# A decoder layer on eight cores: three value projections moved ahead of the gate projections, and the steps that follow them

## The chip, the cores and the metric

The kernel runs as one program on the 8 NeuronCores of a Trainium2 chip. Each core computes 128 of the 1024 output rows and reads all weights itself; no core waits for another. The time is the device time of one execution in microseconds (us), which is that of the slowest core.

## The reference

One layer of a hybrid decoder, depth 1, width 1024, 1024 tokens, in float32:

```python
h = rmsnorm(x) * (1 + scale) + shift          # shift, scale, gate = W_ada silu(c) + b_ada
cb, cc, cx, cz, q, k, v, az, qi, ki, wi = split(h @ w_in)
conv = cb * causal_dwconv3(cc * cx)
score = sum_h wi_h * relu(qi_h . layernorm(ki))          # causal; the 256 best keys of each query
attn = softmax(q . k / 8 - slope_h * dist, over those keys) @ v
y = group_rmsnorm(concat(conv, attn)) * g * silu(concat(cz, az))
out = rmsnorm(x + gate * (y @ w_out)) * final_gain
```

## The kernel before

Each float32 operand of a product is held as a high part (rounded by ScalarE, `slab_high`, L559) and a low part (the rest, subtracted by GpSimd, `slab_low`, L462), and a product is three matmuls: high by high, high by low, low by high. The order of work of each engine is written out by hand, and semaphores join the five programs.

**Weights.** The list `STREAM` names slabs of 512 KB. The SyncE queue issues them in that order (`load`, L384) into a ring of six slots. A slab may be issued when the slab six places ahead of it has been used: a multiplied one by its last matmul (`w_used`), a gate slab (`g0` to `g7`) once it has been added into `gate_part`. By places, the slots of `az0` to `az3` pass to `cz2`, `cz3`, `cb0`, `cb1`; those of `cz0`, `cz1` to `cb2`, `cb3`; of `cz2`, `cz3` to `g0`, `g1`; of `cb0`, `cb1` to `g2`, `g3`; of `cb2`, `cb3` to `q0`, `q1`; of `g0`, `g1` to `q2`, `q3`. `cz0` and `cz1` take the slots of `qi3` and `k3`. `k2` and the value weights `wv` have tiles of their own.

**TensorE (PE).** After the index scores it makes value 0, keys 3, the attention gate `az`, values 1 and 2, the conv gate `cz`, value 3, `cb`, values 4 to 6, `q` and value 7. Each of these is a block of 24 matmuls of 512 columns (values at L1243, projections at L1179 to L1181), keys 3 two of them. A value is made for 128 tokens into a bank of PSUM: values 0 and 1 go into the two halves of `ps_m`, values 2 to 7 into `ps_l`. `az` goes into the half of value 0 and `cz` into that of value 1, so each first waits until DVE has made the value's low part (`v_low`). `values(t)` itself waits for `k_low` at t = 4 and for `v_low` at t of 6 and 7. Then come the conv products (`conv_half`, L1313), the transposes of the scaled queries (`turn_heads`, L1217), the logits (L1294) and the eight heads' softmax and output, in a pipeline with DVE and ScalarE.

**VectorE (DVE).** `value_low` (L902) is the subtraction for a value. The index scores are done when DVE begins `bisect`, 32 steps, each of one pass over 1024 scores (L923) and two small operations that wait for each other, which find the 256th score of each row. The dict `between` puts other operations after some steps: low parts of keys (L861, two operations for one `keys_low`) and of values, and the gates (`gate_z`, L907). Behind the search come the count (L942), the equals (L944), two scans over the equals (L945, L946), two passes that mark the chosen (L948, L949) and one that writes the mask (L951, `selected`). `queries_scaled` (L915, two operations) reads q out of PSUM, after `w_used` of `q3`. `gate_slab_added` (L958) adds a gate slab. `turned_low` (L868) makes the low part of the turned queries, and `mask` (L988) takes the logits of a head.

**ScalarE (ACT).** Between the slabs' high parts it makes the high parts of keys (L597) and values (`value_high`, L649), each as soon as PE has finished, the tanh of the gates (L653), the scaled gate slabs `g1` to `g3` (L674), and the copy of `cb` (L682). It takes them in written order.

**GpSimd (POOL).** Low parts in stream order, the addition of `g1` to `g3` (L505), the low parts of `q0` to `q3`, then `own_joined` (L511), for which the first conv product waits.

Of the kernel before, what the change touches and what calls it, by code (L numbers as in the profile page):

```python
# [70 lines left out]
def build(nc, xt, xo, vecs, w_ki, w_ada, w_v, w_k2, stream, gate_bias, fgain_in, out):  # L71
    with ExitStack() as ctx:
# [254 lines left out]
        def bank_of_k(c):  # L327
            return ps_p[:] if c % 2 else in_halves(ps_l[:, 1, :])
# [212 lines left out]
        def _(act):  # L541
# [15 lines left out]
            def slab_high(name):  # L557
                act.wait_ge(*loaded(name))
                A.activation(part(ring_hi, name), part(ring_raw, name), ACT.Copy).then_inc(w_high, 1)  # L559
# [34 lines left out]
            def keys_high(c):  # L594
                act.wait_ge(w_used, USED[f"k{c}"] + 1)
                for e in range(2):
                    A.activation(key_view(c, e, True), bank_of_k(c)[rows_of(e), :, :], ACT.Copy).then_inc(k_high, 1)  # L597
# [47 lines left out]
            def value_high(t):  # L645
                act.wait_ge(v_mm, t + 1)
                if t == 0:
                    act.wait_ge(rel_added, HEADS)
                A.activation(v_s[:, t, :, 0:HD], groups(bank_of_v(t)), ACT.Copy).then_inc(v_high, 1)  # L649

            def gate_tanh(j, last):
                act.wait_ge(w_used, USED[last] + 1)
                A.activation(z_gate[:, j, :], ps_m[:, j, :], ACT.Tanh, scale=0.5).then_inc(z_tanh, 1)  # L653

            value_high(0)
            slab_high("cz0")
            slab_high("cz1")
            keys_high(3)
            slab_high("cz2")
            slab_high("cz3")  # L660
            gate_tanh(0, "az3")
            value_high(1)
            slab_high("cb0")
            slab_high("cb1")
            value_high(2)
            slab_high("cb2")
            slab_high("cb3")
            gate_tanh(1, "cz3")
            value_high(3)

            def gate_slab_scaled(k):

                act.wait_ge(*loaded(f"g{k}"))
                A.activation(part(ring_raw, f"g{k}"), part(ring_raw, f"g{k}"), ACT.Copy,  # L674
                             scale=silu_c[:, 2, k:k + 1]).then_inc(gate_scaled, 1)

            act.wait_ge(w_used, USED["k3"] + 1)
            act.wait_ge(*loaded("g0"))
            A.activation(gate_part, part(ring_raw, "g0", k=2, n=HALF), ACT.Copy, scale=silu_c[:, 2, 0:1]).then_inc(gate_added, 1)
            gate_slab_scaled(1)  # L680
            act.wait_ge(w_used, USED["cb3"] + 1)
            A.activation(c_b[:], ps_p[:, 0, :], ACT.Copy).then_inc(cb_copied, 1)  # L682
            gate_slab_scaled(2)
            gate_slab_scaled(3)
            value_high(4)
            slab_high("q0")
            slab_high("q1")
            value_high(5)
# [98 lines left out]
        def _(dve):  # L787
# [76 lines left out]
            def turned_low(dst, src, high, done):  # L864
                for half in range(2):
                    dve.wait_ge(high, half + 1)
                    two = slice(2 * half, 2 * half + 2)
                    V.tensor_tensor(dst[:, two, :, 1, :], two_pairs(src, half), dst[:, two, :, 0, :].bitcast(F32),  # L868
                                    ALU.subtract).then_inc(done, 1)
# [30 lines left out]
            def value_low(t):  # L900
                dve.wait_ge(v_high, t + 1)
                V.tensor_tensor(v_s[:, t, :, HD:P], groups(bank_of_v(t)), v_s[:, t, :, 0:HD].bitcast(F32),  # L902
                                ALU.subtract).then_inc(v_low, 1)
# [6 lines left out]
            def queries_scaled():  # L910

                dve.wait_ge(w_used, USED["q3"] + 1)
                for half in range(2):
                    four = slice(4 * half, 4 * half + 4)
                    V.tensor_tensor(doubled(q_raw[:, half, :]),  # L915
                                    groups(ps_p[:, 1, :])[:, four, :].unsqueeze(2).to_broadcast([P, 4, 2, HD]),
                                    head_scale[:, four].unsqueeze(2).unsqueeze(3).to_broadcast([P, 4, 2, HD]),
                                    ALU.mult).then_inc(q_scaled, 1)
# [3 lines left out]
            def bisect(i):  # L922
# [4 lines left out]
                link(V.tensor_scalar(cand[:], cand[:], miss[:, 0:1], bits[:, i:i + 1], ALU.bitwise_xor, ALU.bitwise_xor))  # L927


            between = {0: [(keys_low, 1)], 5: [(value_low, 0)], 8: [(keys_low, 2)], 12: [(keys_low, 3)], 14: [(gate_z, 0)],  # L930
                       16: [(value_low, 1)], 18: [(value_low, 2)], 21: [(gate_z, 1)], 24: [(value_low, 3)],
                       29: [(value_low, 4)]}
            for i in range(BITS + 1):
                bisect(i)
                for step, *of in between.get(i, []):
# [8 lines left out]
            link(V.tensor_scalar(equal, score2, level[:, 0:1], None, ALU.is_equal))  # L944
            link(V.tensor_tensor_scan(rank[:, 0], equal[:, 0], equal[:, 0], 0.0, ALU.add, ALU.max))  # L945
            link(V.tensor_tensor_scan(rank[:, 1], equal[:, 1], equal[:, 1], rank[:, 0, HALF - 1:], ALU.add, ALU.max))  # L946
            value_low(5)
            link(V.scalar_tensor_tensor(equal, rank, cnt[:, 1:2], equal, ALU.is_le, ALU.mult))  # L948
            link(V.scalar_tensor_tensor(rank, score2, level[:, 0:1], equal, ALU.is_le, ALU.subtract))  # L949
            value_low(6)  # L950
            V.scalar_tensor_tensor(score2, rank, NEG, neg_dist, ALU.mult, ALU.add).then_inc(selected, 1)  # L951
            queries_scaled()

            def gate_slab_added(k):

                dve.wait_ge(*loaded(f"g{k}"))
                dve.wait_ge(gate_added, k)
                V.scalar_tensor_tensor(gate_part, part(ring_raw, f"g{k}", k=2, n=HALF), silu_c[:, 2, k:k + 1], gate_part,  # L958
                                       ALU.mult, ALU.add).then_inc(gate_added, 1)

            gate_slab_added(4)
            gate_slab_added(5)
            value_low(7)
            dve.wait_ge(selected, 1)

            def conv_gate():
# [16 lines left out]
            def mask(h):  # L983

                dve.wait_ge(logits_done, h + 1)
                if h >= 2:
                    dve.wait_ge(p_turned, 2 * h - 2)
                V.tensor_tensor_reduce(logit[:, h % 2, :], ps_l[:, 0, :], score[:], -SLOPE[h], 3e38, ALU.add, ALU.min,  # L988
                                       neg_max[:, h:h + 1]).then_inc(masked, 1)
# [43 lines left out]
                                           ALU.subtract).then_inc(y_low, 1)  # L1033

            turned_low(q2, ps_m, q_high, q_low)
            mask(0)
            mask(1)
            gate_slab_added(6)
            for h in range(HEADS):
# [52 lines left out]
        def _(pe):  # L1092
# [71 lines left out]
            def keys_half(c, half):  # L1164
                if half == 0:
                    pe.wait_ge(w_low, SPLIT[f"k{c}"] + 1)
                for kt in range(KT):
                    last = keys(c, kt, half)
                if half == 1:
                    last.then_inc(w_used, 1)  # L1170
# [43 lines left out]
            def turn_heads(src, half, done):  # L1214

                for h in range(4):
                    last = T.transpose(ps_m[:, half, h * P:(h + 1) * P], src[:, half, h * P:(h + 1) * P], ident[:])  # L1217
                last.then_inc(done, 1)
# [44 lines left out]
            def values(t):  # L1263
                value_passes(t, 0, 3 * KT)
# [3 lines left out]
            pe.wait_ge(k_low, 4)  # L1268
            keys_half(3, 0)
            keys_half(3, 1)  # L1270
            pe.wait_ge(v_low, 1)
            project("az", ps_m[:, 0, :])
            values(1)
            values(2)
            pe.wait_ge(v_low, 2)
            project("cz", ps_m[:, 1, :])
            values(3)
            pe.wait_ge(k_low, HEADS)
            project("cb", ps_p[:, 0, :])
            values(4)  # L1280
            values(5)
            values(6)
            project("q", ps_p[:, 1, :])
# [16 lines left out]
            def conv_half(t, a):  # L1300
                if a == 0:
                    if t == 0:
                        pe.wait_ge(own_joined, 2)
                        pe.wait_ge(cb_copied, 1)
                    elif t == 1:
                        pe.wait_ge(q_scaled, 2)
                    else:
                        pe.wait_ge(conv_copied, t - 1)
                name = ("cc", "cx")[a] + str(t)
                pe.wait_ge(*loaded(name))  # L1310
                dst, whole = bank_of_conv(t)[:, a, :], part(ring_raw, name, k=KT, n=P)
                for kt in range(KT):
                    last = T.matmul(dst, whole[:, kt, :], own_h[kt // 4][:, kt % 4, :], start=(kt == 0), stop=(kt == KT - 1))  # L1313
                last.then_inc(w_used, 1)

            conv_half(0, 0)
            conv_half(0, 1)
            pe.wait_ge(z_done, 2)
            pe.wait_ge(q_scaled, 2)
            for half in range(2):  # L1320
                turn_heads(q_raw, half, q_turned)
            conv_half(1, 0)
            pe.wait_ge(v_low, NT)
            logits(0)
# [165 lines left out]
```

## Time and profile before

| | |
|---|---|
| median of 3 runs | 272.01 us (271.35 to 273.27) |
| the profiled execution | 273.33 us |
| its span, first to last instruction, slowest core (2) | 271.5 us |
| spans of cores 0 to 7 | 266.7, 269.4, 271.5, 271.3, 268.6, 265.6, 256.9, 260.2 us |
| mean granted TensorE clock of cores 0 to 7 | 0.870, 0.866, 0.866, 0.861, 0.872, 0.873, 0.946, 0.925 |
| busy, core 2 | PE 235.8, DVE 195.6, ACT 134.0, POOL 134.4 us |

Times of rows are microseconds from the start of the core's span. A granted clock of 1.00 is TensorE's level of 2.4 GHz, one of 0.50 is that of 1.2 GHz. Busy PE counts the modelled ends of pipelined matmuls, so a new matmul can start before the one before it ends.

### The profile page before, as it was taken

Reading aid. Unit: us, or ns where it says so; the run is one execution under the profiler, and the core shown is the slowest. Engines: PE = TensorE matmul, PEld = TensorE weight load, DVE = VectorE, ACT = ScalarE, POOL = GpSimd, SP = SyncE. Lnnn points to the kernel's source line nnn. Section 1 sums busy time; section 2 is a strip of 40 time slices with the busy share of each in tenths; the row PEclk is TensorE's granted clock in tenths of the full one; section 3 lists DMA queues with packets and bytes.
Section 4 is the critical chain, followed back from the end, with each engine's and each line's share of the span. In section 5 each row is a group of like instructions: output and inputs, shape, how many; then the busy total and the mean of one; then the engine's idle time right before and its main releaser. Section 6 shows DMA issues by size and latency. Waiting matters only on the chain.

```text
span 271.5 us, 3031 instructions; the slowest of 8 cores (256.9 to 271.5 us)
## 1 busy us (share of the span) xinstructions
PE 235.8 (87%) x1059; PEld 191.3 (70%) x1059; DVE 195.6 (72%) x332; ACT 134.0 (49%) x189; POOL 134.4 (49%) x131
## 2 busy tenths in 40 slices
PE   7778666999996999999949999999999979697790
PEld 2527445888874788888638888888999859585770
DVE  0685999970464689999998899996443957975544
ACT  1684717774578576107702543300224667699311
POOL 6505473744919619606813557791138467326100
PEclk9797797999997999999979888888888886678887
DMA  7999999747770000028007289037349992000002
GB/s 202 288 317 339 346 343 335 277 122 206 235 213 0 0 2 0 0 81 284 24 1 226 106 243 314 40 84 224 98 136 289 295 335 89 1 1 2 0 0 77
DMA packets 10754, 41.93 MB, mean 154 GB/s; under 512 B 1266, under 2 KB 1266, under 8 KB 9332
## 3 DMA queue, kind: packets, MB, share of 16 engines
q1 hardware_dynamic: 10596, 41.72, 48.7%
q8 instruction: 8, 0.13, 0.2%
q14 instruction: 6, 0.05, 0.1%
q10 hardware_dynamic: 144, 0.03, 0.1%
HBM read 41.22 MB, written 0.52 MB: 154 GB/s over the span
## 4 chain that ended last, share of the span: by engine, by line
PE 53%; DVE 29%; ACT 8%; DMA 5%; issue 3%; SPq 0%; DVEq 0%; ACTq 0%
PE ps_l L1243 12%; DVE over L923 8%; PE ps_p L1313 6%; DMA x_in<-xt 5%; DVE k_s L861 3%; PE ps_l L1190 2%; DVE h_both L823 2%; DVE score L896 2%; DVE cand L927 2%; DVE ada L815 2%; DVE late_b L831 2%; PE ps_p L1179 2%; PE ps_p L1181 2%; PE ps_p L1180 2%; PE ps_l L1294 1%
## 5 line engine op out<-in xcount | busy, mean ns | idle before, releaser
L462 POOL TENSOR_TENSOR ring_lo<-ring_raw,ring_hi 128x1024 fp32r<-128x1024 f32 x29 | 70.2, 2435 | 59.7 <-ACT ring_hi L559 54.9
L559 ACT ACTIVATE ring_hi<-ring_raw 128x1024 fp32r<-128x1024 f32 x29 | 29.7, 1054 | 26.6 <-DMA ring_raw<-stream 26.6
L923 DVE TENSOR_SCALAR_CACHE_REDUCE over<-score,cand 128x1024 bf16<-128x1024 f32 x32 | 40.9, 1278 | 0.9
L1243 PE MATMUL ps_l<-wv_hi,h_both 128*128 128x512 f32 x96 | 33.3, 425 | 0.0
L1243 PEld LDWEIGHTS ps_l<-wv_hi,h_both 128*128 128x128 f32 x96 | 20.4, 213 | 4.1
L1243 PE MATMUL ps_l<-wv_lo,h_both 128*128 128x512 f32 x48 | 20.4, 425 | 0.0
L815 DVE CUSTOM_DVE_ANT_0 ada<-ada,ps_m,vec 128x1024 f32<-128x1024 f32 x16 | 19.8, 1270 | 0.7 <-DMA ada<-w_ada 0.7
L994 DVE TENSOR_TENSOR pt<-ps_l,pt 128x512 fp32r<-128x512 f32 x16 | 10.4, 686 | 10.8 <-ACT pt L725 10.8
L1313 PEld LDWEIGHTS ps_p<-ring_own,ring_raw 128*128 128x128 f32 x128 | 17.7, 222 | 0.5 <-issue 0.3
L1313 PE MATMUL ps_p<-ring_own,ring_raw 128*128 128x130 f32 x128 | 18.0, 308 | 0.0
L649 ACT ACTIVATE v_s<-ps_l 128x512 fp32r<-128x512 f32 x6 | 3.6, 598 | 27.2 <-PE ps_l L1243 27.2
L473 POOL TENSOR_TENSOR x_in<-x_in,r_all 128x1024 f32<-128x1024 f32 x5 | 13.0, 2594 | 7.2 <-DVE h_both L823 7.2
L1099 PE MATMUL ps_l<-ident 128*128 128x512 f32 x18 | 12.0, 798 | 3.2 <-POOL ident L437 1.7
L567 ACT ACTIVATE x_in<-x_in,mod 128x1024 f32<-128x1024 f32 x7 | 8.7, 1244 | 11.2 <-DVE mod L815 8.2
L1179 PE MATMUL ps_m<-ring_hi,h_both 128*128 128x512 f32 x24 | 10.2, 425 | 4.2 <-DVE v_s L902 4.2
L1144 PE MATMUL ps_l<-h_both,wki_cat 128*128 128x512 f32 x16 | 7.2, 450 | 7.4 <-DVE h_both L823 7.4
L1190 PE MATMUL ps_l<-ident,logit 128*128 128x128 f32 x64 | 10.6, 322 | 3.4 <-DVE pt L994 2.5
L823 DVE TENSOR_TENSOR h_both<-x_in,h_both 128x1024 fp32r<-128x1024 f32 (+1 forms) x9 | 11.7, 1311 | 1.6 <-ACT h_both L570 1.6
L491 POOL TENSOR_TENSOR wv_lo<-wv_raw,wv_hi 128x1024 fp32r<-128x1024 f32 x4 | 9.5, 2396 | 6.5 <-ACT wv_hi L608 6.5
L988 DVE CUSTOM_DVE_ANT_0 logit<-ps_l,score 128x1024 f32<-128x1024 f32 x8 | 9.8, 1219 | 4.1 <-PE ps_l L1295 4.1
L1133 PE MATMUL ps_p<-h_both,ring_hi 128*128 128x512 f32 x32 | 12.7, 396 | 0.0
L1134 PE MATMUL ps_p<-h_both,ring_hi 128*128 128x512 f32 x32 | 12.5, 389 | 0.0
(240 smaller groups left out, 616.9 us busy)
## 6 DMA issues: line engine op xcount, KB each, us to landing
ring_raw<-stream SPq DMA_DIRECT2D x45, 512.0 KB, 6.0
ada<-w_ada SPq DMA_DIRECT2D x8, 1024.0 KB, 25.8
x_in<-xt SPq DMA_DIRECT2D x3, 1024.0 KB, 9.4
wv_raw<-w_v SPq DMA_DIRECT2D x4, 512.0 KB, 5.6
x_in<-xt SPq DMA_DIRECT2D x2, 512.0 KB, 14.6
late_b<-stream SPq DMA_DIRECT2D x2, 512.0 KB, 9.0
k_raw<-w_k SPq DMA_DIRECT2D x1, 512.0 KB, 12.0
late_b<-xo SPq DMA_DIRECT2D x1, 512.0 KB, 10.7
```

What stands on the lines that cost most here:

```text
L462: G.tensor_tensor(part(ring_lo, name), part(ring_raw, name), part(ring_hi, name).bitcast(F32), ALU.subtract).then_inc(w_low, 1)
L473: G.tensor_tensor(x_in[:, kt, :], x_in[:, kt, :], r_all[:], ALU.mult).then_inc(x_scaled_late, 1)
L559: A.activation(part(ring_hi, name), part(ring_raw, name), ACT.Copy).then_inc(w_high, 1)
L815: V.tensor_tensor_reduce(ada[kt][:, a, :], ada[kt][:, a, :], silu_row, 1.0, vec[:, bias + kt:bias + kt + 1], ALU.mult, ALU.add, mod[:, a, ...
L823: V.tensor_tensor(h_lo[:, kt, part_of], x_in[:, kt, part_of], h_hi[:, kt, part_of].bitcast(F32), ALU.subtract).then_inc(h_low, 1)
L923: link(V.tensor_scalar(over[:], score[:], cand[:, 0:1].bitcast(F32), 0.0, ALU.is_ge, ALU.add, accum_out=cnt[:, 0:1]))
L1133: T.matmul(dst, hi, h_hi[:, kt, cols(half)], start=(kt == 0), stop=False)
L1134: T.matmul(dst, hi, h_lo[:, kt, cols(half)], start=False, stop=False)
L1179: T.matmul(dst, h_hi[:, kt, OWN:S], hi[:, j, :], start=(kt == 0), stop=False)
L1190: last = T.transpose(dst[:, t * P:(t + 1) * P], src[:, t * P:(t + 1) * P], ident[:])
L1243: ins = T.matmul(dst, h[:, kt, tok], w[:, kt, :], start=(i == 0), stop=(i == 3 * KT - 1))
L1313: last = T.matmul(dst, whole[:, kt, :], own_h[kt // 4][:, kt % 4, :], start=(kt == 0), stop=(kt == KT - 1))
```

## The change

No operation is added or taken away; operations change their places. On TensorE values 1 and 2 go ahead of `az`, value 3 ahead of `cz`, value 4 ahead of `cb`, and the turning of the queries ahead of the first conv products. On ScalarE the high parts follow that order: keys 3 ahead of `cz1`, values 1 and 2 ahead of `cz2`, value 3 between `cb1` and `cb2`, value 4 ahead of the copy of `cb`. On DVE the low parts stand at other steps of the search, value 5 among them, `queries_scaled` stands behind the scans, and the additions of `g4` and `g5` behind `turned_low` and the first `mask`. The loads are issued in the same order.

```diff
@@ ScalarE
-            value_high(0)
-            slab_high("cz0")
-            slab_high("cz1")
-            keys_high(3)
-            slab_high("cz2")
-            slab_high("cz3")
-            gate_tanh(0, "az3")
-            value_high(1)
-            slab_high("cb0")
-            slab_high("cb1")
-            value_high(2)
-            slab_high("cb2")
-            slab_high("cb3")
-            gate_tanh(1, "cz3")
-            value_high(3)
...
+            value_high(0)
+            slab_high("cz0")
+            keys_high(3)
+            slab_high("cz1")
+            value_high(1)
+            value_high(2)
+            slab_high("cz2")
+            gate_tanh(0, "az3")
+            slab_high("cz3")
+            slab_high("cb0")
+            slab_high("cb1")
+            value_high(3)
+            slab_high("cb2")
+            gate_tanh(1, "cz3")
+            slab_high("cb3")
...
             gate_slab_scaled(1)
+            value_high(4)
             act.wait_ge(w_used, USED["cb3"] + 1)
             A.activation(c_b[:], ps_p[:, 0, :], ACT.Copy).then_inc(cb_copied, 1)
             gate_slab_scaled(2)
             gate_slab_scaled(3)
-            value_high(4)
@@ VectorE
-            between = {0: [(keys_low, 1)], 5: [(value_low, 0)], 8: [(keys_low, 2)], 12: [(keys_low, 3)], 14: [(gate_z, 0)],
-                       16: [(value_low, 1)], 18: [(value_low, 2)], 21: [(gate_z, 1)], 24: [(value_low, 3)],
-                       29: [(value_low, 4)]}
+            between = {0: [(keys_low, 1)], 4: [(value_low, 0)], 6: [(keys_low, 2)], 9: [(keys_low, 3)], 10: [(value_low, 1)],
+                       13: [(value_low, 2)], 17: [(gate_z, 0)], 18: [(value_low, 3)], 21: [(gate_z, 1)],
+                       24: [(value_low, 4)], 29: [(value_low, 5)]}
...
-            value_low(5)
+            value_low(6)
+            queries_scaled()
             link(V.scalar_tensor_tensor(equal, rank, cnt[:, 1:2], equal, ALU.is_le, ALU.mult))
             link(V.scalar_tensor_tensor(rank, score2, level[:, 0:1], equal, ALU.is_le, ALU.subtract))
-            value_low(6)
+            value_low(7)
             V.scalar_tensor_tensor(score2, rank, NEG, neg_dist, ALU.mult, ALU.add).then_inc(selected, 1)
-            queries_scaled()
...
-            gate_slab_added(4)
-            gate_slab_added(5)
-            value_low(7)
...
             turned_low(q2, ps_m, q_high, q_low)
+            gate_slab_added(4)
             mask(0)
+            gate_slab_added(5)
             mask(1)
@@ TensorE
             keys_half(3, 0)
             keys_half(3, 1)
+            values(1)
+            values(2)
             pe.wait_ge(v_low, 1)
             project("az", ps_m[:, 0, :])
-            values(1)
-            values(2)
+            values(3)
             pe.wait_ge(v_low, 2)
             project("cz", ps_m[:, 1, :])
-            values(3)
+            values(4)
             pe.wait_ge(k_low, HEADS)
             project("cb", ps_p[:, 0, :])
-            values(4)
             values(5)
...
-            conv_half(0, 0)
-            conv_half(0, 1)
             pe.wait_ge(z_done, 2)
             pe.wait_ge(q_scaled, 2)
             for half in range(2):
                 turn_heads(q_raw, half, q_turned)
+            conv_half(0, 0)
+            conv_half(0, 1)
             conv_half(1, 0)
             pe.wait_ge(v_low, NT)
             logits(0)
```

## Rows read from the trace of the kernel before

**Rows 1.** Stages of core 2: busy by engine, granted clock, DMA share, GB/s.

```profile
139.00:146.60 7.60, 7.31 (x25) 5.88 (x26) 7.25 (x17) 1.02 (x1) 0.00 (x0) 0.78 0.33 98
146.60:159.00 12.40, 12.40 (x50) 10.31 (x49) 10.41 (x25) 4.26 (x6) 8.15 (x4) 0.82 0.58 173
159.00:178.00 19.00, 19.00 (x74) 15.84 (x73) 18.00 (x34) 7.78 (x9) 14.12 (x6) 0.81 0.56 180
...
215.00:240.00 25.00, 20.50 (x105) 17.43 (x104) 19.90 (x31) 18.52 (x29) 13.41 (x9) 0.73 0.42 141
```

**Rows 2.** The same view for core 6, one stage.

```profile
159.00:178.00 19.00, 19.00 (x86) 15.73 (x85) 18.29 (x28) 5.59 (x7) 16.89 (x8) 1.00 0.58 184
```

**Rows 3.** Timeline of PE, core 2: start, duration, instruction, [idle before it, what ended it].

```profile
118.62 0.39 PE L1179 MATMUL ps_m<-ring_hi,h_both 128*128 128x512 f32 x1
...
134.71 0.39 PE L1243 MATMUL ps_l<-wv_hi,h_both 128*128 128x512 f32 x1
139.29 0.61 PE L1179 MATMUL ps_m<-ring_hi,h_both 128*128 128x512 f32 x1 [4.19 <-DVE v_s L902]
```

**Rows 4.** The chain that ended last, core 2: start, duration, what.

```profile
138.55 0.70 DVE v_s L902
...
146.63 6.17 PE ps_l L1243 x24
...
159.10 18.91 PE ps_l L1243 x72
...
190.61 4.27 PE ps_p L1313 x32
194.88 1.05 PE ps_m L1217 x8
```

**Rows 5.** Timeline of DVE, core 2.

```profile
98.87 1.28 DVE L923 TENSOR_SCALAR_CACHE_REDUCE over<-score,cand 128x1024 bf16<-128x1024 f32 x1
...
100.69 2.47 DVE L861 TENSOR_TENSOR k_s<-ps_p,k_s 64x1024 fp32r<-64x1024 f32 x2
103.20 1.28 DVE L923 TENSOR_SCALAR_CACHE_REDUCE over<-score,cand 128x1024 bf16<-128x1024 f32 x1
...
150.23 0.69 DVE L907 SCALAR_TENSOR_TENSOR z_gate<-z_gate,ps_m 128x512 f32<-128x512 f32 x1 [1.42 <-ACT z_gate L653]
...
170.39 0.15 DVE L941 TENSOR_SCALAR level<-cand 128x1 f32<-128x1 f32 x1
...
174.14 3.22 DVE L946 TENSOR_TENSOR_SCAN late_a<-late_b,late_a 128x512 f32<-128x512 f32 x1
...
185.05 1.27 DVE L915 TENSOR_TENSOR late_a<-ps_p,head_scale 128x512 f32<-128x512 f32 x2
188.99 2.67 DVE L958 SCALAR_TENSOR_TENSOR late_b<-ring_raw,silu_c,late_b 128x1024 f32<-128x1024 f32 x2 [2.67 <-DMA ring_raw<-stream]
...
196.14 1.29 DVE L868 TENSOR_TENSOR q<-ps_m,q 128x512 fp32r<-128x512 f32 x2 [3.88 <-ACT q L603]
```

**Rows 6.** Timeline of ACT, core 2.

```profile
122.44 1.06 ACT L559 ACTIVATE ring_hi<-ring_raw 128x1024 fp32r<-128x1024 f32 x1 [12.96 <-DMA ring_raw<-stream]
...
161.35 1.16 ACT L674 ACTIVATE ring_raw<-ring_raw,silu_c 128x1024 f32<-128x1024 f32 x1 [0.58 <-DMA ring_raw<-stream]
```

**Rows 7.** Ring loads (L384) issued from 118 to 135 us, five of them.

```profile
DMA to landing us min/median/max: 3.6/6.1/6.3
```

**Rows 8.** Ring loads (L384) issued from 118 to 160 us, fifteen of them.

```profile
DMA to landing us min/median/max: 3.4/5.6/9.1
```

**Rows 9.** Timeline of POOL, core 2.

```profile
160.85 4.91 POOL L505 TENSOR_TENSOR late_b<-late_b,ring_raw 128x1024 f32<-128x1024 f32 x2 [2.88 <-ACT ring_raw L674]
167.06 4.73 POOL L462 TENSOR_TENSOR ring_lo<-ring_raw,ring_hi 128x1024 fp32r<-128x1024 f32 x2 [1.31 <-ACT ring_hi L559]
173.37 6.18 POOL L462 TENSOR_TENSOR ring_lo<-ring_raw,ring_hi 128x1024 fp32r<-128x1024 f32 x2 [1.57 <-ACT ring_hi L559]
179.50 4.54 POOL L511 TENSOR_TENSOR ring_own<-h_both 128x520 f32<-128x520 f32 x2
```

## The prediction

> **What bounds the kernel now.** I read the stages first, then PE's timeline, then the chain of waits and the other engines beside them. From 146.6 us to 178 us PE is busy without a break [rows 1]; on core 2 that lasts to the conv products at 190.61 [rows 4]. Ahead of it stands the one hole of this part: values 2's last matmul starts at 134.71, so it ends at 135.10, and `cz` starts at 139.29 after 4.19 us of waiting for a low part that DVE makes [rows 3]. The chain shows which: value 1's, at 138.55 [rows 4]. Its value was finished long before; it stood behind step 16 of the search. The hole costs twice. The stage behind it has a clock of 0.78 [rows 1], and `cz` takes 146.63 - 139.29 = 7.34 us [rows 3, 4]. A block at clock 1.00 takes less: `az` and values 1 and 2 are 72 matmuls whose first starts at 118.62 and last at 134.71, so one step is 16.09 / 71 = 0.227 us and a block 5.44 us [rows 3]. At the clock of 0.81 that follows [rows 1], 72 matmuls take 18.91 us, a block 6.30 [rows 4]. So PE's path from 135.10 to 190.61 is 4.19 idle, 7.34 `cz`, 6.17 value 3, 6.30 `cb`, 18.91 values 4 to 6, and 12.60 for `q` and value 7: 55.51 us. DVE's search runs beside it and ends at 170.39 [rows 5].
>
> **TensorE's order: -6.95.** No matmul is removed. Values 1 and 2 need only `wv` and free banks, so up to 135.10 the same three blocks run in another order. Then value 3, which waits for nothing, runs where the hole was: 135.10 + 5.44 = 140.54, and `cz` to 145.98, at full clock if its inputs are there. The fall to 0.81 came near 147 us, when value 3 began [rows 1]; value 4 now stands there, so I give it value 3's 6.17: 152.15. Five blocks of 6.30 follow: `cb` to 158.45, value 5 to 164.75, value 6 to 171.05, `q` to 177.35, value 7 to 183.65. Against 190.61 that is 6.95: 4.19 of idle, 1.90 of half clock, 0.86 because one more block fits ahead of the fall.
>
> **Is value 1's low part there in time?** A step is 100.69 - 98.87 = 1.82 us, `keys_low` takes 103.20 - 100.69 = 2.51 [rows 5], a value's or gate's low part 0.7 [rows 4]. Step 10 ends at 98.87 + 11 x 1.82 + 3 x 2.51 + 0.7 = 127.1, so the low part is done by 128, 12 us before `cz`. Value 1 itself ends at 124.1, where `az` ended before.
>
> **What the ring does.** `az` is now done two blocks later, and `cz2`, `cz3`, `cb0`, `cb1` are issued 10.9 us later than before, from 131 to 135. With 6.1 us to landing [rows 7], 1.06 for a high part [rows 6] and 2.37 for a low part, 4.73 for two [rows 9], `cz3` is issued at 132.4, lands at 138.5, and its low part is done near 142, against 144.6 when `cz` reaches it: cover 2.6. `cb3` is issued when `cz1` is used, 143.3, lands at 149.4, has its low part by 153, and is wanted at 156.9. No wait here; each us beyond those covers would be one of PE's. No DMA is moved past another on SyncE's queue.
>
> **The q slabs: +0.3, between 0 and 3.** `g3` is issued when `cb1` is used, at 155.3; landing 161.4, scaled 1.16 [rows 6], added 2.46 (4.91 for two [rows 9]): 165.0. Behind it on POOL stand four low parts at 2.37: 174.5, or 175.9 if two cost 6.18 as they did beside the scans [rows 9]. PE wants `q3` at 171.05 + 3 x 1.57 = 175.8. With the longest landing of the stage, 9.1 [rows 8], it is 3 us late. I take 0.3, near the median. Behind it `own_joined`, 4.54, ends near 180.5, ahead of the conv products.
>
> **DVE: covered.** The search loses the 1.42 wait for the gate's tanh [rows 5], gets one low part of 0.7 more, and ends near 169.6. The work from there to `queries_scaled` took 185.05 - 170.39 = 14.66, and its second scan ended 6.97 after the search [rows 5]. Now: scans to 176.6, value 6's low part to 177.3, then `queries_scaled`, which waits for `q` at 177.6: 178.9. Queued behind it stand the two marking passes, value 7's low part and the mask pass; who waits for them is the first logits. The rest of the 14.66, 7 us, brings 186, or 186.8 as value 7 lets its low part start at 184.8. `turned_low` takes 1.29 more [rows 5]: 188.1. PE turns the queries at once behind value 7 (q was scaled 5 us earlier) and does three conv halves: 183.95 + 1.05 + 6.41, three halves of 2.135 [rows 4], = 191.4. So logits find their inputs with some 3 us to spare. Had the queries been scaled last, as before, the turn would stand still; that is what its move avoids. `g4` and `g5`, 1.33 each [rows 5], fall into DVE's pauses around the first mask, and cost nothing unless those are gone; then 2.7.
>
> The marking passes read two tiles of SBUF beside POOL's `own_joined`, now as before; the scan of 3.22 beside the low parts of q shows what POOL can cost DVE [rows 5, 9], and the 14.66 holds such passes. If the three passes each cost 3.22 / 2 more than that, 4.8 in all, PE would wait 2 us for the logits' inputs; I take nothing, the row being the same work.
>
> **The sum.** 273.33 - 6.95 + 0.3 = 266.7 for an execution like the profiled one (span 271.5 and 1.83 around it). That execution is 1.32 above the median of 272.01; I put the same 6.65 on the median: 265.4. From the first logits on the order is unchanged and shifts.
>
> **Rivals.**
> *The clock falls earlier.* PE now has no pause before 147. If the 0.81 came at 135, all eight blocks would cost 6.30: 50.4 for 55.51, a gain of 5.1: 266.9. For it: 0.81, once there, stays to 178 under full load [rows 1]. Against: PE ran dense from 118.62 to 135 at 1.00 [rows 3]. The Trainium skill (TensorE: Matmul & The Clock Gate, Part 1) tells of a current limiter that puts a whole die at 13/16 of the clock and holds it there while the load lasts. By that rule the pause may have put the fall off; the trace agrees on the level and not on the whole die, as of the die of cores 4 to 7 two have 0.87 on average and core 6 has 0.95.
> *No fall at all.* Core 6 kept 1.00 [rows 2], and its span is 256.9. Less 6.1 of hole and half clock, plus 2 of `q3`, and 1.83: near 255. Nothing in the order of work promises it.
> *The wait moves to q.* With landings of 9.1 for `g3`, PE waits 3.1 us ahead of `q3`, and if the clock halves there the 1.90 comes back: gain 2.0 to 3.9, 268.1 to 270.0.
> *The tail swallows it.* PE has 4.5 us idle of 25 from 215 to 240 [rows 1], so heads there wait for DVE and ACT. If those were set by loads or gate sums that do not move, the time would stay at 272. Against: each slab of the tail is released by a conv product or a gate sum, which all move forward.
> *Slower: the search waits in ACT's queue.* Value 3's high part stands behind `cb1`'s, and its low part behind step 18: 98.87 + 19 x 1.82 + 3 x 2.51 + 4 x 0.7 = 143.8. `cb1` is issued at 135.1, lands at 141.2, and value 3's high part is done near 143. Any landing over 7 us stops the search one for one. The spare 3 us go first, the gain of 6.65 after 9.7, and it is slower by over 1% from 12.4, a landing of 19. At 22 the time is near 275. The longest landing here is 9.1 [rows 8], against it.
>
> **How the numbers follow.** Forecast 0.60; earlier fall 0.12; wait at q 0.10; no fall 0.04; tail 0.07; search behind ACT 0.07. About 1% is what a measurement of this kernel tells from no change: 269.3 and 274.7. Below the first lie the forecast, the earlier and no fall and most of the wait at q: 0.85; between them the tail and the rest, 0.08; slower 0.07. The range leaves out the no-fall case, the tail and the slower one, and has 1 to 3 us around 265.4 for the q slabs, the earlier fall and the 1.9 us by which runs differ: 262.0 to 269.0.
>
> **What would show it.** `az` starting near 129.5 and value 3 behind it with no idle; `cz` at 140.5 with 5.44 to its name and a clock of 1.00 from 135 to 145; no wait of PE on value low parts; search end near 169.6; value 7's end near 184; the first logits near 191 instead of 198. It is wrong if PE shows idle ahead of `cz2`, `q3`, the turn or the first logits, if the clock falls before 140, or if the stretch from conv to the end grows.

## The result, and the profile after

The changed kernel takes 258.5 us (median of 4 runs, 256.73 to 259.72) where the kernel before takes 272.64 beside it (4 runs, 271.35 to 275.37). These two medians have a ratio of 0.948; the ratio on record, which is not taken from them, is 0.944 with a 95% interval of 0.93 to 0.958. That is 14.1 us less; 6.65 had been forecast, and the time lies below the range. The time is that of the slowest core, and where a pair of cores has TensorE's clock at 0.81 for a long stretch the time is that pair's, so I also compare the spans of the cores whose mean granted clock is above 0.90.

The cores of the changed kernel, span and mean granted clock; the first, the slowest and the last:

```profile
core 0: 252.4 us, clock 0.935
core 1: 257.9 us, clock 0.937
...
core 7: 255.7 us, clock 0.931
```

All eight lie between 251.8 and 257.9, at clocks of 0.931 and more. Before, six of the eight had 0.861 to 0.873. The stages of core 1, beside [rows 1]:

```profile
139.00:146.60 7.60, 7.60 (x35) 6.28 (x35) 7.14 (x15) 3.52 (x4) 6.86 (x3) 1.00 0.43 131
146.60:159.00 12.40, 12.40 (x57) 10.26 (x56) 11.73 (x29) 6.24 (x8) 8.36 (x5) 1.00 0.67 209
159.00:178.00 19.00, 17.63 (x76) 13.76 (x75) 18.22 (x30) 6.33 (x7) 17.87 (x8) 1.00 0.81 258
215.00:240.00 25.00, 17.57 (x107) 14.85 (x107) 19.98 (x41) 19.55 (x43) 11.79 (x5) 0.91 0.01 1
```

Here is the difference in one column: 0.78, 0.82 and 0.81 have become 1.00. From 146.6 to 159 PE makes 57 matmuls where it made 50. The busy share says nothing of it, as PE is full in both. Its timeline, with the waits at the end of the rows:

```profile
118.18 0.39 PE L1241 MATMUL ps_m<-wv_hi,h_both 128*128 128x512 f32 x1
...
129.06 0.39 PE L1177 MATMUL ps_m<-ring_hi,h_both 128*128 128x512 f32 x1
...
134.50 0.39 PE L1241 MATMUL ps_l<-wv_hi,h_both 128*128 128x512 f32 x1
139.94 0.39 PE L1177 MATMUL ps_m<-ring_hi,h_both 128*128 128x512 f32 x1
145.38 0.39 PE L1241 MATMUL ps_l<-wv_hi,h_both 128*128 128x512 f32 x1
...
170.84 0.50 PE L1177 MATMUL ps_p<-ring_hi,h_both 128*128 128x512 f32 x1 [0.68 <-POOL ring_lo L462]
...
173.18 0.50 PE L1177 MATMUL ps_p<-ring_hi,h_both 128*128 128x512 f32 x1 [0.68 <-POOL ring_lo L462]
...
197.01 3.23 PE L1311 MATMUL ps_p<-ring_own,ring_raw 128*128 128x130 f32 x25 [1.38 <-DMA ring_raw<-stream]
```

The idle of 4.19 in [rows 3] is gone: values 1 (118.18), `az` (129.06), value 3 (134.50), `cz` (139.94) and value 4 (145.38) follow each other at 5.44 us a block. Two waits of 0.68 have come inside `q`, for low parts, and one of 1.38 ahead of the last conv products, for a load. The chain that ended last, in the same stretch:

```profile
134.66 5.44 PE ps_l L1241 x24
145.54 5.44 PE ps_l L1241 x24
152.38 5.12 DMA ring_raw<-stream
157.52 1.16 ACT ring_raw L658
158.75 2.41 POOL late_b L505
161.29 2.41 POOL late_b L505
163.70 9.43 POOL ring_lo L462 x4
174.85 5.47 PE ps_l L1241 x24
...
188.80 0.92 DVE late_b L957
189.73 7.15 DMA ring_raw<-stream
197.01 4.01 PE ps_p L1311 x32
```

In [rows 4] DVE's search led to PE and PE alone to the conv products. Now the chain leaves PE twice: a gate slab's load, its scaling, the additions and the four low parts of `q` on GpSimd lead to value 7, and a load stands ahead of the last conv products. The chain puts a gate addition of DVE ahead of that load; what really held it is answered below, under DVE. DVE's own rows, beside [rows 5]:

```profile
126.56 0.69 DVE L901 TENSOR_TENSOR v_s<-ps_m,v_s 128x512 fp32r<-128x512 f32 x1
...
169.15 0.15 DVE L940 TENSOR_SCALAR level<-cand 128x1 f32<-128x1 f32 x1
...
178.75 1.28 DVE L914 TENSOR_TENSOR late_a<-ps_p,head_scale 128x512 f32<-128x512 f32 x2
...
184.43 1.29 DVE L867 TENSOR_TENSOR q<-ps_m,q 128x512 fp32r<-128x512 f32 x2
```

Value 1's low part is done at 127.25, 12.7 us before `cz`, and the search ends at 169.15.

### The profile page after: what moved, and what is told of

The parts are those of the page before. It is cut to its first block, busy times and chain, and to the rows that moved or that the text cites. A ratio compares the mean times of both kernels' runs of the same rounds, so it can differ in the third digit from the quotient of the medians.

```text
span 257.9 us, 3032 instructions; the slowest of 8 cores (251.8 to 257.9 us)
## 1 busy us (share of the span) xinstructions
PE 223.0 (86%) x1059; PEld 179.1 (69%) x1059; DVE 194.8 (76%) x332; ACT 134.3 (52%) x189; POOL 133.3 (52%) x131
## 4 chain that ended last, share of the span: by engine, by line
PE 55%; DVE 14%; DMA 11%; ACT 10%; POOL 6%; issue 2%; SPq 1%; DVEq 0%; ACTq 0%; POOLq 0%
PE ps_l L1241 8%; DMA x_in<-xt 6%; DMA ring_raw<-stream 5%; PE ps_m L1241 4%; POOL ring_lo L462 4%; PE ps_p L1311 4%; PE ps_p L1133 2%; PE ps_p L1131 2%; PE ps_p L1132 2%; PE ps_l L1131 2%; PE ps_l L1133 2%; PE ps_l L1132 2%; DVE h_both L822 2%; PE ps_l L1188 2%; PE ps_m L1177 2%
## 5 line engine op out<-in xcount | busy, mean ns | idle before, releaser
L462 POOL TENSOR_TENSOR ring_lo<-ring_raw,ring_hi 128x1024 fp32r<-128x1024 f32 x29 | 68.9, 2393 | 54.4 <-ACT ring_hi L559 49.6
L1241 PE MATMUL ps_l<-wv_hi,h_both 128*128 128x512 f32 x96 | 30.4, 389 | 0.0
L1241 PEld LDWEIGHTS ps_l<-wv_hi,h_both 128*128 128x128 f32 x96 | 18.0, 188 | 3.8
L1241 PE MATMUL ps_l<-wv_lo,h_both 128*128 128x512 f32 x48 | 18.7, 389 | 0.0
L1311 PE MATMUL ps_p<-ring_own,ring_raw 128*128 128x130 f32 x128 | 15.2, 276 | 1.4 <-DMA ring_raw<-stream 1.4
L1311 PEld LDWEIGHTS ps_p<-ring_own,ring_raw 128*128 128x128 f32 x128 | 14.9, 190 | 2.1 <-issue 1.8
L1188 PE MATMUL ps_l<-ident,logit 128*128 128x128 f32 x64 | 9.7, 301 | 3.8 <-DVE pt L990 2.7
L1349 PE MATMUL ps_m<-pt,v_s 128*128 128x256 f32 x64 | 10.3, 308 | 3.0 <-DVE late_a L1007 2.7
L1131 PE MATMUL ps_p<-h_both,ring_hi 128*128 128x512 f32 x32 | 12.7, 397 | 0.0
L1132 PE MATMUL ps_p<-h_both,ring_hi 128*128 128x512 f32 x32 | 12.7, 397 | 0.0
L1133 PE MATMUL ps_p<-h_both,ring_lo 128*128 128x512 f32 x32 | 12.6, 394 | 0.0
L1349 PEld LDWEIGHTS ps_m<-pt,v_s 128*128 128x128 f32 x64 | 9.2, 209 | 4.2 <-issue 4.0
```

Of the source, the lines that this page charges most:

```text
L462: G.tensor_tensor(part(ring_lo, name), part(ring_raw, name), part(ring_hi, name).bitcast(F32), ALU.subtract).then_inc(w_low, 1)
L1131: T.matmul(dst, hi, h_hi[:, kt, cols(half)], start=(kt == 0), stop=False)
L1132: T.matmul(dst, hi, h_lo[:, kt, cols(half)], start=False, stop=False)
L1133: return T.matmul(dst, lo, h_hi[:, kt, cols(half)], start=False, stop=(kt == KT - 1))
L1188: last = T.transpose(dst[:, t * P:(t + 1) * P], src[:, t * P:(t + 1) * P], ident[:])
L1241: ins = T.matmul(dst, h[:, kt, tok], w[:, kt, :], start=(i == 0), stop=(i == 3 * KT - 1))
```

## The experiments

The question is what took away the 0.81. Three theories: TensorE's pause and restart is what the fall followed, so that without a pause it does not come; the new order of blocks avoids it; or it comes by chance, and the runs of the change were spared. A fourth question is what the change's parts are worth apart. The kernels ran on three chips, A, B and C, with the kernel before beside them on each. The chips differ, so times are compared on one chip. A core or a pair of cores is called fallen where its mean clock is below 0.90; the mean does not tell when the fall came:

| kernel | chip | us, median (range, runs) | median span of cores with a mean clock above 0.90 |
|---|---|---|---|
| before | A | 275.64 (274.34 to 279.78, 7) | 2 cores only |
| two low parts | A | 274.81 (273.69 to 277.55, 6) | 253.9 |
| pause back | A | 278.41 (277.18 to 279.0, 4) | 260.8 (4 cores) |
| pause filled | A | 280.02 (279.44 to 281.82, 6) | 257.4 |
| values alone | A | 275.99 (273.55 to 278.82, 6) | 256.7 |
| before | B | 271.2 (264.76 to 273.52, 7) | 260.0 |
| changed | B | 261.13 (259.04 to 280.07, 4) | 255.7 |
| two low parts | B | 259.28 (256.19 to 275.5, 4) | 253.2 |
| second half alone | B | 265.55 (263.56 to 273.38, 5) | 260.1 |
| before | C | 275.37 (275.17 to 276.94, 7) | 2 cores only |
| `g3` behind the low parts of `q` | C | 274.65 (272.5 to 278.0, 9) | 255.2 |
| half the pause | C | 274.97 (273.62 to 277.38, 6) | 255.4 |
| two low parts and second half | C | 275.76 (272.06 to 276.71, 6) | 253.0 |
| pause back | C | 276.21 (274.63 to 277.82, 6) | none |

**The kernel before and the changed one, seen again (chip B).**

> The kernel before as it is, for a profile on this chip. Theory two starts: cores that do not fall near 52 us fall near 147 us, after the pause, so that most cores have 0.81 somewhere: 271 to 280. Rival chance: where other kernels of these rounds keep 1.00, this one does too, and has 262 to 265.

> The changed kernel as it is, for its clock beside the kernel before on the same chip. Seen so far: the 0.81 began either near 52 us, ahead of all that the change touches, or near 147 us, behind the pause, and it lasted 160 us where it began early. Theory two starts (the early one belongs to the chip, the late one to the pause): where kernels of these rounds have the early fall, this one has it too, and its time is 270 to 276; where they have not, it has no 0.81 at all and 257 to 260. Rival chance: it may fall at 147 us like the kernel before. Rival order (the new order keeps the clock up by itself): 257 to 260 on any chip.

The kernel before gave 272.36 to 273.19 in its own three runs, and its profile has both kinds of core at once. Core 4, its wait and two stages, and then core 2:

```profile
136.18 0.80 PE L1179 MATMUL ps_m<-ring_hi,h_both 128*128 128x512 f32 x1 [4.18 <-DVE v_s L902]
```

```profile
147.00:155.00 8.00, 8.00 (x37) 6.64 (x36) 7.58 (x19) 2.68 (x3) 4.75 (x3) 1.00 0.47 141
155.00:200.00 45.00, 45.00 (x268) 39.74 (x267) 35.45 (x50) 14.58 (x24) 26.92 (x26) 1.00 0.67 219
```

```profile
137.57 0.80 PE L1179 MATMUL ps_m<-ring_hi,h_both 128*128 128x512 f32 x1 [4.19 <-DVE v_s L902]
```

```profile
147.00:155.00 8.00, 8.00 (x33) 6.63 (x32) 6.87 (x16) 3.47 (x5) 4.49 (x4) 0.82 0.40 133
155.00:200.00 45.00, 45.00 (x209) 39.01 (x208) 33.52 (x50) 10.37 (x14) 23.43 (x13) 0.81 0.55 171
```

Both have the pause; both are full of work afterwards; one falls and the other doesn't. Cores 4 and 5 kept 1.00 and have spans of 259.5 and 259.3, the six others fell and have 266.5 to 270.5. So a fall costs a core some 9 us (chip B's medians for the kernel before: 268.9 fallen, 260.0 not), and as the slowest core sets the time, one fallen pair is enough: 9 of the 10 runs on this chip had one. The changed kernel had two fallen pairs in 1 of its 4 runs, the one of 280.07.

**Only two low parts moved (chips A and B).** The kernel before, with value 1's low part three steps earlier and the first gate two later:

```diff
-   12: [(keys_low, 3)], 14: [(gate_z, 0)], 16: [(value_low, 1)], 18: [(value_low, 2)],
+   12: [(keys_low, 3)], 13: [(value_low, 1)], 16: [(gate_z, 0)], 18: [(value_low, 2)],
```

> The kernel before with two entries of the search changed: value 1's low part after step 13 instead of 16, the attention gate after 16 instead of 14. TensorE keeps its old order of blocks; only its pause ahead of cz should go. Theory pause (the fall of the granted clock to 0.81 follows on the 4.2 us pause and the restart of TensorE on all cores): no 0.81 from 147 us on, and a time of 257 to 261 us. Rival order (the fall comes from the old order of blocks, with values 4 to 6 in one stretch): 0.81 stays from about 145 us, and the time is 264 to 267. Rival chance (the clock of a run has nothing to do with the kernel): the clock is that of the kernel before in the same rounds, and the time 6 to 7 us below it.

> The kernel before with value 1's low part after step 13, once more, beside the changed kernel. Theory two starts: no core falls between 130 and 160 us. With the early fall 273 to 276; without it 257 to 261, level with the changed kernel, since TensorE has no pause in either. Rival order: 4 us or more above the changed kernel in the same rounds.

The order of blocks is the old one, and the pause is gone. Core 6 on chip A, full of work at 1.00 where the pause and the fall had been:

```profile
130.00:139.00 9.00, 9.00 (x41) 7.48 (x40) 8.50 (x21) 1.85 (x3) 4.18 (x3) 1.00 0.35 106
139.00:146.00 7.00, 7.00 (x32) 5.79 (x32) 6.68 (x14) 3.53 (x5) 5.65 (x3) 1.00 0.54 165
155.00:178.00 23.00, 23.00 (x110) 19.30 (x109) 22.04 (x39) 6.08 (x8) 14.47 (x8) 1.00 0.55 173
```

On chip B this gave 258.67, 256.19, 259.89 and once 275.5: as fast as the whole change, and its unfallen cores faster by 2.5. On chip A the time hardly moved, and the profile shows why. Core 2 there:

```profile
44.00:50.00 6.00, 5.93 (x26) 4.93 (x27) 6.00 (x11) 3.44 (x4) 4.75 (x2) 1.00 0.97 332
54.00:60.00 6.00, 6.00 (x24) 4.99 (x23) 4.69 (x7) 4.71 (x5) 2.39 (x1) 0.81 0.26 67
...
185.00:205.00 20.00, 20.00 (x113) 18.27 (x112) 11.26 (x13) 2.76 (x7) 3.07 (x5) 0.81 0.54 163
214.00:222.00 8.00, 8.00 (x53) 6.63 (x52) 6.98 (x11) 5.79 (x10) 5.07 (x7) 1.00 0.99 281
```

This is another fall: it comes at about 52 us, ahead of everything that was changed, and ends after 205. On chips A and C cores 0 to 3 have it in nearly every run, whichever kernel runs. On such a core PE is late: `cz` starts at 142.98, and in [rows 4] value 1's low part is done by 138.55 + 0.70 = 139.25 even at its old step. So there is nothing to win: the fallen cores of chip A have medians of 270.5 before, 270.95 with the two low parts and 270.85 with the values alone, and they set the time. The times of chips A and C therefore say little of the change, and the times expected for these kernels cannot be tried on them; the spans of cores 4 to 7 can.

**The pause filled, in the old order (chip A).** 18 matmuls into a bank that `cb` overwrites stand where PE would idle; they add work, and their result goes nowhere.

```diff
+            pe.wait_ge(k_low, HEADS)
+            for _ in range(18):
+                T.matmul(ps_p[:, 0, :], h_hi[:, 0, 0:P], wv_hi[:, 0, :], start=True, stop=True)
             pe.wait_ge(v_low, 2)
             project("cz", ps_m[:, 1, :])
-            pe.wait_ge(k_low, HEADS)
             project("cb", ps_p[:, 0, :])
```

> The kernel before with 18 matmuls of 512 columns put into the pause ahead of cz; their result is overwritten by cb. The order of blocks and the time at which cz may start stay as before. Theory pause: no half clock and no 0.81; the 4.2 us stay, so the time is 4 to 5 us above e1_two_lows, 261 to 265. Rival order: only the 1.9 us of half clock go, 0.81 stays: 270 to 271. If more work on TensorE is what brings 0.81, it comes earlier than 147 us, and the time is 271 or more.

Core 6, the matmuls that fill the pause and the stages behind it:

```profile
134.06 4.24 PE L1277 MATMUL ps_p<-wv_hi,h_both 128*128 128x512 f32 x18
```

```profile
139.00:146.00 7.00, 7.00 (x32) 5.78 (x31) 6.61 (x17) 1.06 (x1) 1.51 (x1) 1.00 0.54 171
146.00:152.00 6.00, 6.00 (x28) 4.95 (x28) 5.41 (x12) 3.90 (x5) 4.24 (x3) 1.00 0.42 150
155.00:178.00 23.00, 23.00 (x103) 19.04 (x102) 22.05 (x39) 8.38 (x10) 18.21 (x8) 1.00 0.60 195
```

`cz` comes as late as before and the order is the old one, but there is neither half clock nor 0.81: more work, no fall. The unfallen cores have 257.4, 3.5 above those of the two low parts on the same chip. Cores 0 to 3, which fall early, pay for the 18 matmuls (280.02).

**The pause put back, in the new order (chips A and C).** The changed kernel with the low parts late again:

```diff
-   9: [(keys_low, 3)], 10: [(value_low, 1)], 13: [(value_low, 2)], 17: [(gate_z, 0)], 18: [(value_low, 3)],
+   9: [(keys_low, 3)], 17: [(gate_z, 0)], 19: [(value_low, 1), (value_low, 2)], 20: [(value_low, 3)],
```

> The changed kernel with value 1's and value 2's low parts after step 19 and value 3's after step 20, so that cz waits some 4 us while the new order of blocks stays. Theory pause: the clock falls to 0.81 within 10 us of the restart on most cores, and the time is 269 to 274 us. Rivals order and chance: the clock stays at 1.00 after the half-clock stage, and the time is that of the changed kernel plus 6.1 for the pause and the half clock, less 1.4 of waiting for q: 262 to 264.

> The changed kernel with the pause put back, once more. Theory: a core that keeps its clock has the changed kernel's 255.7 plus 6.1 for pause and half clock less the 1.4 that q no longer waits: 260 to 261; and pairs of cores that had not fallen early fall within 15 us of the restart in some of the executions, where the changed kernel had none in 32 pairs. Rival (the late fall comes from the old order of blocks): no late fall at all.

Core 6 on chip C, the wait and the stages behind it:

```profile
141.90 0.80 PE L1177 MATMUL ps_m<-ring_hi,h_both 128*128 128x512 f32 x1 [4.20 <-DVE v_s L901]
```

```profile
130.00:139.00 9.00, 7.70 (x34) 6.03 (x33) 8.53 (x20) 6.61 (x7) 5.82 (x3) 1.00 0.64 205
139.00:146.00 7.00, 4.10 (x10) 3.27 (x11) 6.73 (x14) 0.00 (x0) 3.60 (x2) 0.55 0.05 6
146.00:152.00 6.00, 6.00 (x27) 4.96 (x26) 1.94 (x6) 2.40 (x3) 2.40 (x1) 0.95 0.79 251
155.00:178.00 23.00, 23.00 (x89) 19.08 (x89) 18.77 (x40) 9.40 (x11) 17.19 (x8) 0.81 0.63 189
```

A pause of 4.20, half the clock, back to full (1.00 from 147 to 151), then 0.81 (from 152): the sequence of the kernel before, a few us later, as the pause is later. On chip C all 12 pairs of cores 4 to 7 (6 runs, two pairs) end with mean clocks below 0.90. On chip A two pairs kept their clock; their four cores have 260.8, near the 260 to 261 reckoned for the pause without the fall.

**Half the pause (chip C).** Value 1's low part behind step 15 instead of 16, in the kernel before:

```diff
-   16: [(value_low, 1)],
+   15: [(value_low, 1)],
```

> The kernel before with value 1's low part after step 15 instead of 16, so that the pause of TensorE ahead of cz is 2.3 us instead of 4.2. If the full length is needed for the late fall to 0.81, no pair of cores falls behind it, and cores at 1.00 have a median span near 257 (260.0 less 1.9, and 255.5 if the half clock goes as well). If any pause does it, pairs fall near 147 us as often as with the kernel before (11 pairs of 40 on one chip, most of those that had not fallen early on the other), and those cores have 266 to 272.

PE idles 2.37 us there, the clock is 0.86 from 130 to 139 on core 6, and in this profile no core falls afterwards; by their mean clocks 3 of the 12 pairs of cores 4 to 7 did in its six runs. Neither expectation fits: behind the shorter pause the fall was rarer and not gone, if those three came late, which no profile shows. What decides it stays open.

**Chance.** The profiles settle it core by core. Of cores that have 1.00 at 120 to 130 us, I count those that have 0.81 or 0.82 at 155 to 178:

| kernels | profiles | cores at 1.00 ahead of the pause's place | of them at 0.81 behind it |
|---|---|---|---|
| pause of 4.2 us (before, before again, pause back twice, second half alone) | 5 | 30 | 18 |
| pause of 2.4 us | 1 | 4 | 0 |
| no pause (the other eight) | 8 | 46 | 0 |

By the mean clocks of the single runs it is the same: on cores 4 to 7 of chips A and C, 26 of 28 pairs of the kernel before and 18 of 20 with the pause back are below 0.90, 8 of 66 in the kernels without a pause, and the one of these 8 that stands in a profile has 0.81 already at 54 to 60. (Pairs of one run are not independent of each other.) Counted by pairs, as the cores fall, the first row is 9 of 15 and the last 0 of 23.

On chip B the mean clocks alone would not decide it: 14 of 60 pairs with the pause are fallen and 4 of 32 without. These four stand in two runs that have no profile (280.07 and 275.5). Three of them have cores at 0.785 to 0.843, below every core that fell late in a profile (0.846 to 0.873), so I take them for early falls; the fourth, with cores at 0.899 and 0.885 and spans of 259.0 and 257.3, is hardly longer than an unfallen one. When they fell is not shown.

**The change's two halves apart (chips A, B and C).** Values alone: the changed kernel with its second half (queries, turn, `g4` and `g5`, low parts 6 and 7) undone. Second half alone: the kernel before with only that; and the same added to the two low parts. The core of the second half:

```diff
-            value_low(5)
+            value_low(6)
+            queries_scaled()
...
-            queries_scaled()
...
             turned_low(q2, ps_m, q_high, q_low)
+            gate_slab_added(4)
             mask(0)
+            gate_slab_added(5)
```

In the two kernels on the old order the values' low parts keep their places, so there value 5's stands first.

> The changed kernel with the second half of the change undone: conv products ahead of the turn again, queries scaled behind the mask pass, g4, g5 and value 7's low part ahead of it as before. Theory: the values' order carries the gain, and the turn then waits for the scaled queries behind conv only if DVE is late; DVE's queries come some 5 us later than in the changed kernel while TensorE has 3.7 us of conv products to do first, so it costs 0 to 2 us: 258.5 to 261. Rival: the second half carries some of the gain in clock or in time, 262 or more.

> The kernel before with the second half of the change alone: queries scaled between the scans, values 6 and 7's low parts ahead of the mask pass, the turn ahead of conv, g4 and g5 behind. TensorE's pause ahead of cz stays. TensorE does the same work behind value 7 in another order, so the theory expects no gain: within 1.5 us of the kernel before, 0.81 at 147 us included where the early fall is absent. Rival: the second half starts conv or the logits earlier, and gains 2 us or more.

> The kernel before with the two entries of the search changed as in e1_two_lows and with the second half of the change (e5_second_half_alone). Theory: the pause is all that mattered, and the second half is worth nothing: cores that keep their clock have a median span of 253 to 254, as in e1_two_lows_again; no late fall. Rival (the second half pays once the pause is gone, as conv waits less): 251 to 252. Rival (it costs, by a later scan or later gate slabs): 255 or more.

The second half by itself changes nothing: the unfallen cores have 260.1 with it and 260.0 without (chip B), 253.0 and, on another chip, 253.2 on top of the two low parts. Its 265.55 against 271.2 is fewer fallen pairs (2 of 20, against 12 of 40), though the pause is all there (4.18 on core 2). All that it moves stands behind the search, some 20 us after the fall, so with so few runs I take that for chance. Values alone leave the unfallen cores at 256.7, which lies with the whole change (255.7 on chip B). The two low parts alone have 253.9 beside the 256.7 on chip A and 253.2 beside the 255.7 on chip B. So nearly all the gain is the early low part, and the order of blocks costs 2.5 to 2.8 us on an unfallen core.

**`g3` added behind the low parts of `q` (chip C).** This asks whether `q`'s new waits are what it costs.

```diff
-            for k in range(1, 4):
+            gate_slab_joined(1)
+            gate_slab_joined(2)
...
+            gate_slab_joined(3)
```

> The changed kernel with GpSimd's addition of g3 behind the four low parts of q instead of ahead of them. In the changed kernel TensorE waits 1.4 to 2.3 us inside q for those low parts on cores at clock 1.00. Theory (q's low parts are the price of the new order): these waits go, and a core that keeps its clock has a median span of 253 to 254 instead of 255.7; cores that fall before 100 us gain nothing. Rival (the following work hides them): span unchanged within 0.5.

A miss. The waits in `q` shrink, and others come. All the waits of core 4 from 160 to 200:

```profile
169.81 0.50 PE L1182 MATMUL ps_p<-ring_hi,h_both 128*128 128x512 f32 x1 [0.36 <-POOL ring_lo L462]
177.90 1.06 PE L1220 MATMUL ps_m<-ident,late_a 128*128 128x128 f32 x8 [0.96 <-DVE late_a L919]
195.42 3.82 PE L1316 MATMUL ps_p<-ring_own,ring_raw 128*128 128x130 f32 x32 [2.07 <-DMA ring_raw<-stream]
```

PE reaches the turn sooner and waits 0.96 for DVE's queries, and 2.07 for a load ahead of the last conv products. Unfallen cores have 255.2, as good as the change has on chip B (255.7). The load's wait is not the new order's: the two low parts alone have one of up to 1.74 there in their profile on chip B. Inside `q` that kernel has no wait on any core, where the changed kernel has 0.9 to 2.3 on all eight. So by the rows the waits in `q` are what came with the new order, and DVE's queries stand close behind them; how the 2.5 to 2.8 divide is not shown.

## Why the prediction missed

**The step that failed.** "The fall to 0.81 came near 147 us, when value 3 began [rows 1]; value 4 now stands there, so I give it value 3's 6.17", and "Five blocks of 6.30 follow". The fall was taken for something that comes at a time. The runs show it as something that follows TensorE's pause: filled, the pause has no fall behind it, in the old order too; put back, it has one in the new order too. Value 4, `cb`, values 5 and 6 took 5.44 each, `q` 7.54 with its waits, and the clock stayed at 1.00 to 205 us. The span of the slowest core shrank by 13.6 (271.5 to 257.9), 7.0 more than the 6.65 forecast. Of these, 3.6 are there by the end of value 7 (180.32 for 183.95) and 5.0 by the first logits (186.4 for 191.4). The rest came behind, where only a shift was forecast: the clock from 215 to 240 is 0.91 for 0.73. What inside the chip joins the pause to the fall, and why some pairs of cores and some chips fall oftener, no run here shows.

**Its size.** Chip B's runs without a fallen pair are 264.76 before (263.56 to 265.55 with the second half) and 259.04 to 262.05 changed: some 4.5 of the 14.1 us, and these are the hole and the half clock less the new waits. The other 9 to 10 are what the fall cost the slowest core. The rival "No fall at all" had this, near 255 with a chance of 0.04, and the range left it out. Its sum is right for the core that it was made for: 256.9 - 6.1 + 2 = 252.8 for core 6, which has 251.9 in the changed kernel. But the slowest core sets the time, and that is core 1 with 257.9. I weighed the rival by core 6 alone and found nothing in the order of work that would bring it about. Cores 6 and 7 had the pause too (4.17 and 4.18) and kept 1.00; that shows that the fall does not always follow the pause, and says nothing of a core without one, of which the trace of before has none.

**The hole.** Right: 4.19 and the half clock are gone, `cz` started at 139.94 (140.5 forecast) and took 5.44 at a clock of 1.00; value 1's low part was done at 127.25 (127.1 to 128).

**The `q` slabs.** Mis-sized: +0.3 stood in the sum, and the waits are 0.68 + 0.68 on core 1, 0.67 + 1.13 on core 2. With PE at full clock `q` is wanted earlier, while GpSimd's four low parts take 9.46 as reckoned. The upper end of 3 held.

**DVE.** The search's end, 169.15 for 169.6, was right; the marking passes took 1.28 each, without the contention that I priced at 2 us of PE, and the turned low part ended at 185.7, ahead of the first logits at 186.4. That `g4` and `g5` cost nothing held as far as the rows show. PE waits 1.38 on core 1 and 0.81 on core 2 ahead of the last conv products, and the chain names a gate addition, but the additions were not late. On core 1 `g4`, whose slot that load takes, was added by 186.9. The load went out at 189.73, 0.38 behind the one ahead of it in SyncE's queue, at 189.35, which itself waited for conv products. In the two low parts alone, where `g4` and `g5` are added ahead of the turned queries as before, the same two loads are again 0.38 apart (189.47 and 189.85, core 5), and PE waits 1.74. What holds the load is its place in the queue.

**The earlier fall.** The rival of 266.9, a fall near 135, did not come: in the profile of the result no core has a clock below 1.00 between 90 and 205 us, with PE busy for 112 of these 115 us or more. The Trainium skill (TensorE: Matmul & The Clock Gate, Part 1) tells of a limiter that takes the whole die to 13/16 and holds it while the load lasts. The level agrees, 0.81. The rest does not: in every profile that has a fall the cores fall by pairs (0 and 1, 2 and 3, and so on), one die can hold pairs of both kinds, and the eight dense cores just named do not fall. The early fall of core 2 above ended near 212 us with PE busy in every us from 203 to 216, though with smaller matmuls among them than at its start. Here the measurement decides.

## What to carry to other kernels

A short wait of TensorE can cost more than its own length and the half clock behind it: look at the granted clock of every core well behind the pause, and ask whether the level there came by itself or followed the pause. A price taken from a stage whose clock was reduced holds only if what reduced it stays; forecast both cases, and weigh them by more than one core. Before a whole reordering, try the one operation that the pause waits for: here a low part three steps earlier did as much as the change.

## What was not expected of the hardware

TensorE's clock falls to 0.81 in pairs of cores, and at two places: near 52 us, which on two of the chips hit cores 0 to 3 in nearly every run of any kernel and ended after 205 us, and near 146 to 156 us, in 18 of 30 cores behind a pause of 4.2 us and in none of 46 without one. A fall of the second kind costs a core some 9 us here. On the chips with the first kind the change moves the time little, since the cores that set it have no pause to lose.
